# Identity products and a split gate row on TensorE in the norm ahead of an MLP

**Profile.** How to read it: one execution, slowest core, us unless ns; L and a number is a source line. 1 busy time by engine, 2 the same in 40 slices (tenths; PEclk the granted TensorE clock), 3 DMA queues, 4 the chain that set the end, 5 groups by cost and what they waited for, 6 DMA issues and landing times.

```text
span 352.5 us, 4415 instructions; the slowest of 8 cores (349.7 to 352.5 us)
## 1 busy us (share of the span) xinstructions
PE 323.2 (92%) x1474; PEld 241.1 (68%) x1474; DVE 281.4 (80%) x510; ACT 184.9 (52%) x308; POOL 25.0 (7%) x51
## 2 busy tenths in 40 slices
PE   4489999899999799999998999959999999999993
PEld 1367778689887446777676644427888888888882
DVE  3489996999984898979898948758788887887763
ACT  2657511232435547766666302246788688766741
POOL 2000001000400780000001000010000000000000
PEclk9999999999999999999999999865888888888887
DMA  6999993394499999999977989999999999991001
GB/s 164 316 329 301 295 335 132 126 251 164 118 301 305 330 324 314 327 314 321 312 266 226 244 263 317 292 308 345 319 339 326 344 326 334 308 332 50 2 0 60
DMA packets 31848, 91.49 MB, mean 260 GB/s; under 512 B 2957, under 2 KB 7757, under 8 KB 31698
## 3 DMA queue, kind: packets, MB, share of 16 engines
q1 hardware_dynamic: 31298, 89.62, 80.0%
q0 software_dynamic: 528, 1.59, 1.8%
HBM read 90.67 MB, written 0.52 MB: 259 GB/s over the span
## 4 chain that ended last, share of the span: by engine, by line
issue 38%; DVE 28%; PE 23%; ACT 5%; DMA 3%; SPq 1%; POOL 1%; DVEq 0%; POOLq 0%; ACTq 0%
PE ps L1366 4%; PE ps L1549 4%; DVE junk L782 3%; DVE junk L807 3%; DMA ada<-in_w_ada_t 3%; DVE kvf L915 2%; DVE h_lo L842 2%; DVE pt_lo L1043 2%; PE ps L1515 2%; DVE negm L1005 2%; DVE ssq L853 2%; DVE kv_lo L845 2%; DVE t_cos L891 1%; PE ps L1463 1%; PE ps L1207 1%
## 5 line engine op out<-in xcount | busy, mean ns | idle before, releaser
L772 DVE TENSOR_TENSOR w_lo<-raw,w_hi 128x1024 fp32r<-128x1024 f32 x64 | 77.5, 1224 | 19.9 <-ACT w_hi L520 19.9
L520 ACT ACTIVATE w_hi<-raw 128x1024 fp32r<-128x1024 f32 x64 | 67.4, 1058 | 33.1 <-PE ps L1209 27.5
L1207 PE MATMUL ps<-kv_hi,h_hi 128*128 128x512 f32 (+2 forms) x104 | 38.5, 370 | 9.6 <-DVE kv_lo L845 9.5
L782 DVE SCALAR_TENSOR_TENSOR junk<-raw,silu 128x1024 bf16<-128x1024 f32 x32 | 39.1, 1221 | 1.1
L1208 PE MATMUL ps<-kv_lo,h_hi 128*128 128x512 f32 (+2 forms) x104 | 37.7, 362 | 0.0
L1209 PE MATMUL ps<-kv_hi,h_lo 128*128 128x512 f32 (+2 forms) x104 | 37.5, 360 | 0.0
L1207 PEld LDWEIGHTS ps<-kv_hi,h_hi 128*128 128x128 f32 x104 | 20.2, 194 | 16.2 <-DVE h_lo L842 10.7
L1366 PE MATMUL ps<-raw,h_own 128*128 128x512 f32 x64 | 30.6, 600 | 0.3 <-ACT gate_a L677 0.3
L1207 PE MATMUL ps<-w_hi,h_hi 128*128 128x512 f32 x64 | 29.2, 456 | 1.2 <-DVE h_lo L1158 1.2
L1208 PE MATMUL ps<-w_lo,h_hi 128*128 128x512 f32 x64 | 28.7, 448 | 0.0
L1209 PE MATMUL ps<-w_hi,h_lo 128*128 128x512 f32 x64 | 28.5, 446 | 0.0
(11 more groups left out here) (264 smaller groups left out, 639.7 us busy)
## 6 DMA issues: line engine op xcount, KB each, us to landing
raw<-in_w_fc SPq DMA_DIRECT2D x64, 512.0 KB, 10.8
raw<-in_w_ada_t SPq DMA_DIRECT2D x32, 512.0 KB, 14.7
raw<-in_w_main SPq DMA_DIRECT2D x24, 512.0 KB, 15.2
ada<-in_w_ada_t SPq DMA_DIRECT2D x16, 512.0 KB, 13.7
xt<-in_x_t SPq DMA_DIRECT2D x8, 512.0 KB, 13.0
raw<-in_w_out SPq DMA_DIRECT2D x8, 512.0 KB, 5.8
kv_raw<-in_w_kv SPq DMA_DIRECT2D x8, 396.0 KB, 13.6
raw<-in_w_br_pool SPq DMA_DIRECT2D x4, 512.0 KB, 16.4
```

Source lines behind the costliest of these rows:

```text
L520: act.activation(w_hi[SPLIT_OF[n]][:, :], w[:, :], ACT.Copy).then_inc(unit_hi, 1)
L772: dve.tensor_tensor(w_lo[SPLIT_OF[n]][:, :], landed(dve, ("unit", n))[:, :], full(w_hi[SPLIT_OF[n]][:, :]), ALU.subtract) \
L782: dve.scalar_tensor_tensor(out=junk[:, :], in0=w[:, :], scalar=0.5, in1=silu[:, :], op0=ALU.mult, op1=ALU.mult, accum_out=col).then_inc(la ...
L1207: pe.matmul(dst, wh, mh, start=start, stop=False, skip_group_check=skip)
```

**Starting point.**

| | us |
|---|---|
| three runs | 354.30, 353.02, 354.21; median 354.21 |
| the profiled execution's own time | 354.27 |
| its span on the slowest core (core 6) | 352.5 |
| spans of the other cores | 349.7 to 352.2 |
| mean granted TensorE clock of the cores | 0.920 to 0.931 |

**Reference program.**

```python
def reference(x, c, w_ada, ...):
    for l in range(DEPTH):
        mod = silu(c) @ w_ada[l] + b_ada[l]
        sh1, sc1, gt1, sh2, sc2, gt2 = split(mod, 6)
        ...
        y = merged @ w_out[l]
        x = x + gt1 * rms_norm(y, g_post_mix[l])

        h = rms_norm(x, g_pre_mlp[l]) * (1.0 + sc2) + sh2
        y = jnp.square(jax.nn.relu(h @ w_fc1[l])) @ w_fc2[l]
        x = x + gt2 * rms_norm(y, g_post_mlp[l])
    return x
```

**Change tried.** The two halves of gate row 1 are issued apart, with a wait for the first half of `x1` between them, and products of the identity with itself are issued behind each half (six, five) and behind the transposes of `xn` (four). Their results go to a bank of PSUM that nobody reads before it is written anew.

```diff
             ins.then_inc(unit_mm, 1)
-        gate_rows(1)
+
+        def keep_clock(n):
+
+            for _ in range(n):
+                pe.matmul(ps[:, 3, 0:P], ident[:, :], ident[:, :], start=True, stop=True)
+
+        gate_rows(1, (0,))
+        keep_clock(6)
+        pe.wait_ge(x1_made, 1)
+        gate_rows(1, (1,))
+        keep_clock(5)
         pe.wait_ge(gt_made, 2)
         for half in range(2):
             pe.wait_ge(xn_made, half + 1)
             transposed(xn, half, 6, h2_mm)
+        keep_clock(4)
```

**Effect.** New time over old: 0.9935, so faster.

| | before | after |
|---|---|---|
| median of 14 runs, us | 353.99 | 352.10 |
| ratio after/before, 95% interval | | 0.9935 [0.9919, 0.9951] |
| profiled execution: own time; span, us | 354.27; 352.5 (core 6) | 352.16; 350.3 (core 1) |
| spans of all cores, us | 349.7 to 352.5 | 347.0 to 350.3 |

The change takes 0.65% off, 2.3 us of 353.99. Two of the 14 runs after took 366 us, with cores of one die at a lower clock, and the ratio leaves such runs out, which is why the medians differ by 1.9 us only. The page after: TensorE's totals and the 40 slices of its busy share and of its clock.

The account below looks back on a forecast made before the run. The prediction took a chain as the bound: output unit's last products, norm, transposes, MLP's first products, then TensorE without pause. Holding the clock at 0.81 gains 2.3 us plus 0.3 us, 2.6 us: 351.6 us, range 350.4 to 353.9.

Parts of the forecast that it names:

- The MLP's start behind a fallen clock costs 2.3 us: MLP's first products behind the norm: 6.1 us at clock 0.50 shrink to 3.8 us at 0.81, 2.3 us gained.
- The transposes give 0.3 us: Transposes of `xn` ahead of the MLP: 1.94 us shrink to 1.2, only the first half on the chain, 0.3 us gained.
- The products fit into the norm: TensorE's gap in the norm: identity products, about 0.28 us each, fill it and hold nothing up by more than some tenths.
- The sum, 2.6 us and 351.6 us: Whole kernel: 2.3 us from the MLP's products plus 0.3 us from the transposes, 2.6 us gained, giving 351.6 us.
- The other side, a clock that falls all the same and a 0.6 us delay: Behind the transposes: clock falls as before, four products at 0.50 hold the MLP up by 0.6 us: 354.8 us.

**Why the prediction was right, and where its sizes were off.**

The main cause: ahead of the change TensorE rested 3.25 us (3.64 on two cores) in the norm in front of the MLP, its granted clock fell to 0.50 (1.2 GHz) on all eight cores, and the first 3 to 6 us of the MLP's products ran at that level, on six cores the transposes too, in whole or in part. With the fifteen identity products no core fell, and from the gate row's start to the MLP's last product the slowest core took 113.4 us instead of 116.3. The kernel went from 353.99 to 352.10 us, ratio 0.9935 [0.9919, 0.9951].

1. *The MLP's start behind a fallen clock costs 2.3 us.* Right: the MLP took 107.67 us on the slowest core before and 105.31 on the slowest after, 2.4 us less. The Trainium skill, "TensorE: Matmul & The Clock Gate", section "What's actually happening", says that the throttled state is the default and that activity releases it; this trace agrees, with 0.50 behind the rest before and no 0.50 in any window after.
2. *The transposes give 0.3 us.* Too small: 0.5 us (8.62 to 8.11 from the gate row's start to the MLP). Run with the gate row split and no products, where four cores kept the clock at 1.00 and four fell to 0.50, the kernel showed 8.01 against 8.61 us for the same instructions. I had counted only the first half of the transposes. At 0.50 all eight were on the chain: VectorE, which takes the second half, began at 237.59 us, right behind their end at 237.55.
3. *The products fit into the norm.* Right: 0.27 us each (the first six and the row's second half start 1.61 us apart), 0.28 estimated; the transposes still wait 0.18 us for `xn` and start 5.52 us behind the gate row's start, as before. But the four behind them do not end "long before" the MLP's first product: they end 0.27 us before it.
4. *The sum, 2.6 us and 351.6 us.* The stretch from the gate row's start to the MLP's last product gained 2.9 us on the slowest core, the kernel 2.3 us. In the profiled executions the slowest core after was another one, whose gate row began 0.6 us later; it was 0.7 us behind already at 205 us, ahead of all that the change touches. That the kernel's 2.3 us come so near the 2.6 is in part luck, as far as this pair of executions shows: a sum too small by 0.3 us met a core that came 0.6 us late.
5. *The other side, a clock that falls all the same and a 0.6 us delay.* It did not come about. With only the last four products in place, two cores had it, and it cost 0.2 us: 8.81 and 8.82 us from the gate row's start to the MLP, against 8.61 on fallen cores with the row split and no products.

Of the two things that the change does, the products are the one that counts. The split row alone left the time as it was (0.9997 [0.9981, 1.0013]), with four and six cores of eight at 0.50. The products without the split held the clock on all eight cores and gained (0.9965 [0.9943, 0.9988]). Those 0.35% come from another chip than the changed kernel's 0.65%, and the two intervals just overlap. The traces show where a part of the gain can go there: the MLP runs at 1.00, and some cores wait for their weights. With the row split and no products, two of the four cores that kept the clock waited 8.1 and 8.6 us for loads and ended with the same span (338.1 us) as one that had lost it; the other two hardly waited, and ended at 334.2 and 334.4 us. At 0.81 no split in the MLP waited for a load, and the gain is kept.

It is not settled how many products are needed. Without the last four, two cores of eight still fell, for some 3 us. With the last four alone five of eight fell, but on three of them the clock was up again at about the MLP's first product, and the ratio, 0.9967 [0.9946, 0.9988], is that of all fifteen without the split. Behind these four the MLP ran at 0.50 for about 2.5 us at most; with the row split and no products it was 3 to 6 us on the fallen cores.

**What to carry to other kernels.**

Look in the clock's line of the page for a dip behind a short serial stage, and read the product's pitch right behind it: what the dip cost here was the time spent there at the lower level (3 to 6 us of the MLP), not the rest itself. Where buffers and program order allow, products whose result nobody reads can fill the rest, if they end before the next real product is ready; check each core for it, since the slowest one sets the time. Before counting the gain, see on each core whether TensorE or the loads pace the work behind: here it was kept where nothing waited for loads (an MLP of 91.1 us) and lost where 8 us of such waits came in (93.8 us).

**What the runs showed of the hardware.**

- Whether a rest lets the clock fall isn't the same from core to core: with three rests of about 1.6, 1.7 and 1.4 us the clock fell on four of eight cores in one execution and six of eight in another. With rests of 0.3, 0.6 and 1.4 us it fell on two of eight.
- How long the clock stays down varies as well: before, it came back between 241 and 245 us, after about 7 to 10 us, though the MLP had begun between 237.3 and 238.8 us on every core.
- The 0.81 limit holds cores apart: before, at 226 us, cores 2 and 3 were granted 0.81, and cores 0 and 1 of the same die 1.00.
